# Output projections of a two-layer streaming encoder: the first mixed rows made in a buffer apart from H, and both blocks taking rows in turn

**Profiler page.** One profiled execution on the slowest core, in us unless ns is written; L12 is line 12 of the kernel. 1 busy time (PEld: TensorE's weight loads), 2 busy tenths in 40 slices (PEclk: granted clock), 3 DMA queues, 4 the chain that ended last, 5 costly groups with the idle time before them and its releaser, 6 DMA issues.

```text
span 1532.1 us, 23457 instructions
## 1 busy us (share of the span) xinstructions
PE 1481.9 (97%) x9336; PEld 1412.4 (92%) x9336; DVE 828.1 (54%) x1206; ACT 457.1 (30%) x775; POOL 704.4 (46%) x463
## 2 busy tenths in 40 slices
PE   6999999999999999999999999989999999989997
PEld 5999888888799989999889999989999999989996
DVE  7112656556644646346267001397897878893114
ACT  5111434345542131320241000315345161560001
POOL 5353222222222334323336444357777676767552
PEclk9999999999999999999999999999999999999998
DMA  4311011100010101101103223211111111122223
GB/s 188 109 49 42 29 44 30 54 31 15 30 34 35 33 34 41 35 32 45 35 28 122 92 70 100 71 42 43 55 55 56 42 56 56 56 72 85 84 84 117
DMA packets 29340, 89.30 MB, mean 58 GB/s; under 512 B 3600, under 2 KB 8784, under 8 KB 29264
## 3 DMA queue, kind: packets, MB, share of 16 engines
q1 hardware_dynamic: 19632, 64.27, 12.4%
q10 hardware_dynamic: 9632, 23.91, 4.9%
HBM read 76.64 MB, written 11.67 MB: 58 GB/s over the span
## 4 chain that ended last, share of the span: by engine, by line
PE 89%; DVE 4%; issue 3%; POOL 3%; DMA 0%; ACT 0%; ACTq 0%; POOLq 0%; DVEq 0%; SPq 0%
PE ps L409 55%; PE ps L580 11%; PE ps L455 7%; PE ps L519 2%; PE ps L553 2%; PE ps L540 2%; PE ps L741 2%; POOL w_hi L372 1%; PE ps L812 1%; POOL w_lo L376 1%; PE ps L656 1%; PE ps L640 1%; PE ps L651 1%; DVE arena L1263 1%; PE ps L632 1%
## 5 line engine op out<-in xcount | busy, mean ns | idle before, releaser
L372 POOL TENSOR_TENSOR w_hi<-raw,ones 128x512 fp32r<-128x512 f32 x226 | 343.0, 1518 | 782.8 <-PE ps L409 448.0
L409 PE MATMUL ps<-H,w_hi 128*128 128x364 f32 (+1 forms) x2700 | 550.8, 331 | 26.3 <-DVE H L1228 13.8
L409 PEld LDWEIGHTS ps<-H,w_hi 128*128 128x128 f32 x2700 | 463.6, 190 | 31.0 <-issue 21.5
L409 PE MATMUL ps<-H,w_lo 128*128 128x364 f32 x1668 | 369.2, 330 | 0.0
L376 POOL TENSOR_TENSOR w_lo<-raw,w_hi 128x512 fp32r<-128x512 f32 x226 | 357.3, 1581 | 17.7
L409 PEld LDWEIGHTS ps<-H,w_lo 128*128 128x128 f32 x1668 | 291.7, 190 | 0.0
L580 PE MATMUL ps<-H,w_hi 128*128 128x364 f32 (+1 forms) x672 | 144.2, 338 | 0.8 <-DVE Y L1354 0.8
L409 PE MATMUL ps<-Yr,w_hi 128*128 128x364 f32 (+1 forms) x636 | 141.3, 331 | 0.0
L455 PE MATMUL ps<-w_hi,H 128*128 128x256 f32 (+1 forms) x720 | 131.0, 282 | 2.9 <-ACT Y L919 1.2
L1581 DVE TENSOR_TENSOR arena<-ps,arena 128x1092 f32 (+1 forms) x15 | 19.4, 1296 | 204.8 <-PE ps L409 204.8
L580 PEld LDWEIGHTS ps<-H,w_hi 128*128 128x128 f32 x672 | 111.8, 188 | 14.8 <-issue 10.9
(11 more groups left out here) (206 smaller groups left out, 1794.3 us busy)
## 6 DMA issues: line engine op xcount, KB each, us to landing
raw<-weights SPq DMA_DIRECT2D x113, 512.0 KB, 3.5
arena<-xT ACTq DMA_DIRECT2D x15, 546.0 KB, 4.8
x_scratch<-arena ACTq DMA_DIRECT2D x8, 546.0 KB, 5.5
arena<-x_scratch ACTq DMA_DIRECT2D x8, 546.0 KB, 3.6
arena<-k_scratch ACTq DMA_DIRECT2D x8, 304.0 KB, 4.6
yT<-arena SPq DMA_DIRECT2D x2, 768.0 KB, 3.8
yT<-arena SPq DMA_DIRECT2D x2, 576.0 KB, 3.4
k_scratch<-Y ACTq DMA_DIRECT2D x2, 512.0 KB, 2.7
```

Of the source, the lines that this page charges most:

```text
L372: pool.tensor_tensor(w_hi[:, s, cols].rearrange("p (k n) -> p k n", n=P), raw[:, s, cols].rearrange("p (k n) -> p k n", n=P), every_tile_ones,
L409: mm = pe.matmul(sets[st][:, c, 0:n_cols], lw[:, s, w], rx[:, k, c * CW:c * CW + n_cols], start=(first and n == 0 and m == 0), stop=(last ...
```

**Starting point.**

| what | value |
|---|---|
| time, median of 3 runs | 1535.85 us (1534.81 to 1543.43) |
| time of the profiled execution | 1533.91 us |
| its span in the profile | 1532.1 us |
| PE (TensorE matmul) busy | 1481.9 us, 97% |
| VectorE (DVE), GpSimd (POOL), ScalarE (ACT) busy | 828.1 us, 704.4 us, 457.1 us |
| chain that ended last, share of TensorE | 89% |

**Reference program.**

```python
def _even_layer(x, past, norm_g, w_in, w_lr, b_lr, sinks, gla_g, w_out):
    h = _rmsnorm(x, norm_g)
    z = h @ w_in
    aq, ak, av, bq, bk, bv, blr, gate = _split(z, SPLIT_EVEN)
    ...
    ao = _sink_alibi_attention(qb, kb, vb, key_ok, sinks).reshape(b, tl, A_WIDTH)
    ...
    bo = _rmsnorm(bo, gla_g).reshape(b, tl, B_WIDTH).astype(x.dtype)
    y = jnp.concatenate([ao.astype(x.dtype), bo], axis=-1) * jax.nn.silu(gate)
    return x + y @ w_out, new_k, new_v, s_new

def _odd_layer(x, hist, h0, norm_g, w_in, conv_w, conv_b, w_ra, b_ra, w_ri, b_ri, lam, w_out):
    h = _rmsnorm(x, norm_g)
    xb, gate = _split(h @ w_in, (C_WIDTH, C_WIDTH))
    ...
    _, hs = lax.associative_scan(_lin_comb, (a, bterm), axis=1)
    y = hs.astype(x.dtype) * jax.nn.silu(gate)
    return x + y @ w_out, new_conv, hs[:, -1]
```

**Patch.** In the even layer the first two rows are rounded into a new view, early_hi, of arena columns that the last head no longer uses; in the odd layer the first three are rounded into the part of ur that held the rounded convolution output. ScalarE does this while TensorE works on the last input block, VectorE writes the rests of these rows then, and the other rows still go to H after the block. In the first pair of blocks TensorE takes the early rows for set 0, then for set 1, then one row at a time for both sets by turns. Behind the last row ScalarE copies the early rows into H, and TensorE's second pair and VectorE's residual adds wait for these copies (early_copied). In the even layer the gate's tanh and the root move from before rows 2 and 4 to before rows 4 and 5 on ScalarE, and one of the gate's operations from before row 2 to before row 4 on VectorE.

```diff
--- before.py
+++ after.py
@@ -177,6 +177,8 @@
         arena = sb("arena", [P, ARENA])
         ur = sb("ur", [P, 2, 3, TOK], F32R, at=arena_at)
 
+        early_hi = sb("early_hi", [P, 2, TOK], F32R, at=arena_at)
+
         def part(at, *shape):
             n = int(np.prod(shape))
             assert at + n <= ARENA
@@ -296,7 +298,7 @@
         sq2_done, sq2_added, gn_done, gn_std, gn_rstd, gs_done, bn_done, b_done = (sem(n) for n in (
             "sq2_done", "sq2_added", "gn_done", "gn_std", "gn_rstd", "gs_done", "bn_done", "b_done"))
 
-        y_hi_done, y_lo_done = sem("y_hi_done"), sem("y_lo_done")
+        y_hi_done, y_lo_done, early_copied = sem("y_hi_done"), sem("y_lo_done"), sem("early_copied")
         lam_act, nsp_ready, cur_ready, xc_zeroed = (sem(n) for n in (
             "lam_act", "nsp_ready", "cur_ready", "xc_zeroed"))
         cv_step, cv_done, u_hi_done, u_lo_done, cvo_done = (sem(n) for n in (
@@ -683,7 +685,7 @@
             gla_head(B_HEADS - 1, True)
 
 
-            def out_projection(kt, base, use, ready, last_apart):
+            def out_projection(kt, base, use, ready, last_apart, early):
 
                 def pair(i, first):
                     for half in range(2):
@@ -691,14 +693,15 @@
                         if not half:
                             pe.wait_ge(drained[0], use[0] + i)
                         if first:
-                            for k in range(3):
-                                out_tile(0, kt, half, k, piece, ready)
-                            for k in range(kt):
-                                if k + 3 < kt:
-                                    out_tile(0, kt, half, k + 3, piece, ready)
-                                if k == 0 and not half:
+                            n_early = 0 if half else len(early)
+                            for s in range(2):
+                                if s and not half:
                                     pe.wait_ge(drained[1], use[1])
-                                out_tile(1, kt, half, k, piece + 1, ready)
+                                for k in range(n_early):
+                                    out_tile(s, kt, half, k, piece + s, ready, early[k])
+                            for k in range(n_early, kt):
+                                for s in range(2):
+                                    out_tile(s, kt, half, k, piece + s, ready)
                         else:
                             for s in range(2):
                                 if s and not half:
@@ -706,6 +709,7 @@
                                 project(1 - s, range(half * kt, (half + 1) * kt), piece + s, H, Yr, s,
                                         first=not half, last=half == 1).then_inc(piece_done, 1)
                 pair(0, True)
+                pe.wait_ge(early_copied, 2 if kt == KD else 5)
                 with pe.Fori(1, KD // 2 - last_apart) as i:
                     pair(i, False)
                 for n in range(4 if kt == KD else 0):
@@ -715,14 +719,14 @@
                     project(piece % 2, range(n % 2 * kt, (n % 2 + 1) * kt), piece, H, Yr, n // 2,
                             first=n % 2 == 0, last=n % 2 == 1).then_inc(piece_done, 1)
 
-            def out_tile(s, kt, half, k, piece, ready):
+            def out_tile(s, kt, half, k, piece, ready, hi=None):
                 row = half * kt + k
-                mm = project(1 - s, [row], piece, H, Yr, s, first=(row == 0), last=(row == 2 * kt - 1), at0=k,
-                             ready=(y_lo_done, ready))
+                mm = project(1 - s, [row], piece, H if hi is None else hi, Yr, s, first=(row == 0),
+                             last=(row == 2 * kt - 1), at0=k, ready=(y_lo_done, ready))
                 if k == kt - 1:
                     mm.then_inc(piece_done, 1)
 
-            out_projection(8, PC_OE, USE_OE, 0, 1)
+            out_projection(8, PC_OE, USE_OE, 0, 1, [early_hi, early_hi])
 
 
             U_hi, U_lo = ur[:, 0, :, :], ur[:, 1, :, :]
@@ -837,7 +841,7 @@
                               diag[:, tiles[0]:tiles[-1] + 1, :].rearrange("p t n -> p (t n)")[:, 0:b - a],
                               start=True, stop=True).then_inc(bc7_done, 1)
 
-            out_projection(6, PC_OO, USE_OO, MIX, 1)
+            out_projection(6, PC_OO, USE_OO, MIX, 1, [ur[:, 0, :, :]] * 3)
             last_blocks()
 
 
@@ -1065,11 +1069,14 @@
                     values(i + 1, 1)
                     return
 
+                act.wait_ge(q_ready, B_HEADS)
+                for k in range(2):
+                    act.activation(early_hi[:, k, :], Y[:, k, :], ACT.Copy).then_inc(y_hi_done, 1)
                 act.wait_ge(piece_done, PC_OE)
-                for k in range(MIX):
-                    if k == 2:
+                for k in range(2, MIX):
+                    if k == 4:
                         gate_tanh_b(1)
-                    if k == 4:
+                    if k == 5:
                         root()
                     if k == MIX - 2:
                         act.wait_ge(b_done, B_HEADS)
@@ -1078,6 +1085,8 @@
             with act.Fori(0, B_HEADS - 1) as i:
                 head(i, False)
             head(B_HEADS - 1, True)
+            for k in range(2):
+                act.activation(H[:, k, :], early_hi[:, k, :].bitcast(F32), ACT.Copy).then_inc(early_copied, 1)
 
 
             def lambda_logs():
@@ -1150,6 +1159,9 @@
                        .then_inc(drained[vi % 2], 1)
                     if m == 0:
                         u_high(2)
+                    if last and m == 2:
+                        for k in range(3):
+                            act.activation(ur[:, 0, k, :], Y[:, k, :], ACT.Copy).then_inc(y_hi_done, 1)
                     act.wait_ge(drained[vr % 2], u[vr % 2] + vr // 2 + 1)
 
                     act.activation(aa, tr, ACT.Exp, bias=cur_n[:, m, 0:1], scale=cur_n[:, m, 0:1]).then_inc(c_a, 1)
@@ -1162,8 +1174,8 @@
                     act.activation(th, th, ACT.Sqrt).then_inc(c_sqrt, 1)
                     if last and m == 2:
                         act.wait_ge(piece_done, PC_OO)
-                        mix_high(0)
-                        mix_high(1)
+                        mix_high(3)
+                        mix_high(4)
                     act.wait_ge(c_b, G + m + 1)
                     act.wait_ge(drained[vg % 2], u[vg % 2] + vg // 2 + 1)
                     act.activation(gc, cgz, ACT.Tanh, scale=0.5).then_inc(c_tanh, 1)
@@ -1171,10 +1183,12 @@
             with act.Fori(0, KC // 3 - 1) as g:
                 group(g, False)
             group(KC // 3 - 1, True)
-            with act.Fori(2, KC - 1) as k:
+            with act.Fori(5, KC - 1) as k:
                 mix_high(k)
             act.wait_ge(c_y, KC)
             mix_high(KC - 1)
+            for k in range(3):
+                act.activation(H[:, k, :], ur[:, 0, k, :].bitcast(F32), ACT.Copy).then_inc(early_copied, 1)
             act.dma_start(conv_out, cvo[:, :, :]).then_inc(small_saved, 16)
             act.dma_start(lru_out, lro[:, :, :]).then_inc(small_saved, 16)
             act.wait_ge(x1_saved, 16 * KD)
@@ -1444,7 +1458,8 @@
             def split_mix(k):
 
                 dve.wait_ge(y_hi_done, k + 1)
-                dve.tensor_tensor(Yr[:, k, :], Y[:, k, :], H[:, k, :].bitcast(F32), ALU.subtract)\
+                hi = early_hi if k < 2 else H
+                dve.tensor_tensor(Yr[:, k, :], Y[:, k, :], hi[:, k, :].bitcast(F32), ALU.subtract)\
                    .then_inc(y_lo_done, 1)
 
             def head(i, last):
@@ -1530,6 +1545,9 @@
                 dve.tensor_tensor(sq2[:, 0, :], sq2[:, 0, :], sq2[:, 1, :], ALU.add).then_inc(sq2_added, 1)
                 gate_in(0)
                 gate(0)
+                if last:
+                    split_mix(0)
+                    split_mix(1)
                 gate_in(1)
                 if not last:
                     mean_square()
@@ -1586,6 +1605,7 @@
                     dve.wait_ge(acc_done, KD * n + 2 * i + s)
                     dve.tensor_tensor(acc, acc, sq, ALU.add).then_inc(acc_done, 1)
 
+                dve.wait_ge(early_copied, 2 if n == 1 else 5)
                 with dve.Fori(0, KD // 2 - 1) as i:
                     for s in range(2):
                         residual(i, s)
@@ -1669,6 +1689,11 @@
                        .then_inc(u_lo_done, 1)
                 for m in range(3):
                     vr, vi, vg = (c_use(m, n) for n in range(3))
+                    if last and m == 2:
+                        for k in range(3):
+                            dve.wait_ge(y_hi_done, MIX + k + 1)
+                            dve.tensor_tensor(Yr[:, k, :], Y[:, k, :], ur[:, 0, k, :].bitcast(F32), ALU.subtract)\
+                               .then_inc(y_lo_done, 1)
 
                     dve.wait_ge(c_a, 2 * G + 2 * m + 2)
                     dve.scalar_tensor_tensor(th, sa, 1.0, th, ALU.add, ALU.mult).then_inc(c_w, 1)
@@ -1687,8 +1712,8 @@
```

(6 more changed lines are left out.)

**After the run.** The kernel now needs 0.75% more time.

| | before | after |
|---|---|---|
| time, median | 1535.86 us | 1549.91 us |
| lowest to highest of 10 runs | 1534.81 to 1543.70 us | 1547.24 to 1552.78 us, and one of 1826.47 us |
| ratio of the times | | 1.0075, 95% interval 1.0056 to 1.0093 |
| span of the profile | 1532.1 us | 1546.3 us |
| PE busy | 1481.9 us | 1483.9 us |

The account below looks back on a forecast made before the run. TensorE was taken to bound the kernel, 1481.9 of 1532.1 us busy. Gains of 4.8 (even) and 5.2 us (odd) made 10, less half a microsecond for new small waits: 1526.3 us, between 1522.5 and 1532.0.

Parts of the forecast that it names:

- The waits for the first rests and the slow products behind them: Starts of both output projections: waits of 3.2 us (even) and 6.0 (odd), slow triples some 1.6 and 2.4; mostly removed.
- The odd layer's sum: Start of the odd output projection: 8.4 us to win less 3 for the second accumulator, taken as about 5.2 us.
- the early subtractions delay the draining of the second accumulator: Odd layer, VectorE: draining end moves from 1364.2 to about 1368 to 1371, so TensorE stands 1 to 3 us.
- The copies back and the waits for them: Five copies of early rows back into H: they and their waits end far ahead of their use.
- half a microsecond of new small waits: Allowance for new small waits, place not named, left off the 10 us gain to give 1526.3 us.
- The other side: Odd layer's delayed chain again costs about 8 us, later rows come late, even gain cancelled: about 1537 us; slower 0.04.
- the two places: Starts of the even and odd output projections: at most 13.2 us removable, 4.8 + 5.2 = 10 us expected.

**Why the prediction was wrong.**

The weights of the first pair of output blocks come in four pieces: the first and second hold the first half of the rows, for one accumulator and the other, the third and fourth the second half, and the third is split into the slot of the first. The main cause of the measured slowdown: taking the rows in turn left 3 us between the end of the first weight piece and the need for the fourth, and GpSimd, which works in a fixed sequence, has two halves (four operations) to split in between. TensorE waited 10.9 us for them in the even layer and 5.6 us in the odd one. It is shown from both sides. The kernel before with only the rows in turn took 1555.61 us beside 1538.16 (ratio 1.0105) and had a wait of 10.7 us for GpSimd; the changed kernel with only GpSimd's sequence turned around, the fourth piece's first half ahead of the third's second, took 1528.63 us beside 1538.16 (ratio 0.9925) and had no wait for those weights.

Point by point:

- *The waits for the first rests and the slow products behind them go: 4.8 us less in the even layer, about 5.2 us less in the odd one.* Right. The waits are gone from the trace. With GpSimd's sequence turned around, so that no wait for weights was in the way, the stretch from the even layer's last input block to the end of its output projection was 5.2 us shorter than before (217.8 against 222.9 us), and the odd layer, from its first input block to its last output block, 4.1 us shorter (467.5 against 471.6). The odd layer's sum was 8.4 less 3, which is 5.4 and not 5.2; nothing hangs on it.
- *In the odd layer the early subtractions delay the draining of the second accumulator, and TensorE stands 1 to 3 us for it.* Right: the three subtractions took 6.99 us among GpSimd's operations, and the wait was 2.3 us.
- *The copies back and the waits for them cost nothing.* Right: no wait of TensorE is put down to them.
- *The sum had no other term but half a microsecond of new small waits.* This is the step that failed. The change had two parts, and the new order of the rows was taken as free. Its price could be estimated from the trace of before: GpSimd's four operations took 9 us there, from 807.2 to 816.3, and TensorE wanted them at 819.1, so the three-row lead of the first accumulator, 12 us from the end of the first piece to the need for the fourth, had 2.8 us to spare. Cutting the 12 us to 3 us with the same four operations gives a wait of 2.2 us at the 1.3 us of an undisturbed operation and 6.2 us at the 2.3 us of a disturbed one, in each layer. The odd layer's wait, 5.6 us with four operations in 8.5 us, came out near the second.
- *The other side, were it to come, would come from the odd layer's delayed chain, at 1537 us.* The time did go up, to 1549.91 us, but through weights and most of all in the even layer.

The size in the even layer has a second cause. The GpSimd operation that asked at 807.3, while VectorE ran back to back until 815.95, took 9.79 us. With a gap made in VectorE's run the wait fell from 10.9 to 3.7 us and the time to 1542.59 us beside 1538.16 (ratio 1.0025). But the run hurts only through the order, which puts GpSimd on TensorE's path: with GpSimd's sequence turned around its operation still took 10.28 us, and TensorE did not wait for it.

With the early rows kept and the three-row lead put back the kernel took 1533.00 us beside 1538.16 (ratio 0.9953): no wait for those weights, but 3.2 us for the rest of a late row. So the lead has a price on the row side; what it buys, the time in which GpSimd splits, is what the new order gave away.

By the two profiles the 14.2 us between the spans are 8.2 in the even projection (9.5 less the 1.3 by which it starts sooner), 3.2 from the odd layer's input projection to the end of its output projection but the last block, 1.8 around the norm between the layers, and 1.0 ahead of all this. The 1.8 and the 1.0 lie where the change does nothing, and their cause stays open.

**What to carry to other kernels.**

A consumer that runs ahead on one accumulator isn't only waiting less for its rows; it also hands back its weight slot sooner, and a producer that refills slots in a fixed sequence lives on that lead. Before evening out such an order, take from the trace when each slot half is given back, add what the producer has queued ahead of the half that is wanted next, and compare with when it is wanted. And price the parts of a change one by one: here the early rows, with GpSimd's sequence turned to suit the new order, made the two places 9.3 us shorter, where 10 were forecast, and the new order alone, without that, took the kernel from 1538.16 to 1555.61 us.

**What the runs showed of the hardware.**

GpSimd and VectorE, both reading two operands from SBUF, took turns in one of two ways. In the kernel before they alternated: GpSimd's operations took 2.1 to 2.35 us and VectorE's six subtractions 13.90 us together. After the change the same six took 7.32 us in one go, and GpSimd's operation, which asked at 807.30, ended at 817.09, past the ends of eight VectorE operations. The odd layer before has the second way too, at a place where nothing waited for it:

```profile
1377.69 8.07 POOL L372 TENSOR_TENSOR w_hi<-raw,ones 128x512 fp32r<-128x512 f32 x1 [10.11 <-PE ps L409]
```

The Trainium skill, page "SBUF — State Buffer", section "Who interferes with whom", says that the port pair which the two share is an exclusive lock, and that a VectorE instruction with two SBUF inputs contends for it with a GpSimd instruction that reads SBUF. The traces agree on the contention (2.3 us against 1.3 for one GpSimd operation), but the 9.79 us reach past the ends of several VectorE instructions, which that section doesn't tell of; the measurement decides. What makes the one way or the other come about these runs don't settle.

Behind the norm's 18 one-column matmuls the granted clock of TensorE was 1.00 before (989.5 to 994 us) and 0.66 after (999 to 1004 us), with the same instructions ahead of it and no new wait. The 24 matmuls there took 4.19 us before and 5.72 us after; that is 1.5 us of the 1.8 us above. In the profiles of the other runs the 5.72 us stand wherever the rows went by turns (three runs), and the 4.19 us where the lead was put back. With one profile of each kernel that may be chance, and the reason stays open.
